# Layer 0's two frequency transforms in three products of high and low parts

## The edit

In layer 0, wave and conv take each operand in a high part (rounded to fp32r by ScalarE) and a low part (what is left, by VectorE) and add three products: high by high, high by low, low by high. The low parts overwrite the float32 operands, so layer 1 loads its halves of both tables again. The casts stand in ScalarE's list ahead of panel KV's evacuation, in ZC 1 and in BC1 0; the subtractions stand in VectorE's list ahead of the weight subtraction of VS 0, in U 0 and in MA0 0. The edge table's cast and subtraction move to the first of these places. In layer 1 only the reloads change.

```diff
         merge = place("merge", [P, 2, 2, W])
         glu = place("glu", [P, 2, W], F32, at_gate)
+        glu_lo = place("glu_lo", [P, 2, W], F32R, at_gate)
...
         taps_f = place("taps_f", [P, 2, W])
+        wave_hi = place("wave_hi", [P, 2, W], F32R, at_taps)
+        at_wave = cursor[0]
         wave_f = place("wave_f", [P, 2, W])
+        wave_lo = place("wave_lo", [P, 2, W], F32R, at_wave)
+        at_to = cursor[0]
         to_f = place("to_f", [P, 2, 2, P])
+        to_lo = place("to_lo", [P, 2, 2, P], F32R, at_to)
+        at_from = cursor[0]
         from_f = place("from_f", [P, 2, 2, P])
+        from_lo = place("from_lo", [P, 2, 2, P], F32R, at_from)
...
         v = place("v", [P, 3, 2, HD])
+        from_hi = place("from_hi", [P, 2, 2, P], F32R, at_k)
...
+        at_pair = at_branch + 4 * WT * 2 * (P + CHUNK)
+        glu_hi = place("glu_hi", [P, 2, W], F32R, at_pair)
+        to_hi = place("to_hi", [P, 2, 2, P], F32R, at_pair + 8 * W)
...
                 16: ((from_f, from_waves, from_f_loaded),),
-                UNITS_OF[1, "Q"][0]: ((conv_w[0:BLOCK], conv_taps[1], conv_w_loaded),),
+                UNITS_OF[1, "Q"][0]: ((conv_w[0:BLOCK], conv_taps[1], conv_w_loaded),
+                                      (to_f[:, OWN], to_waves[:, OWN], to_f_loaded), (from_f[:, OWN], from_waves[:, OWN], from_f_loaded)),
...
+                elif kind == "wave" and L == 0:
+                    pe.wait_ge(to_split, 1)
+                    pe.wait_ge(glu_split, 1)
+                    for t in (OWN, PREV):
+                        for n, (a, b) in enumerate(((to_hi, glu_hi), (to_hi, glu_lo), (to_lo, glu_hi))):
+                            mm = nc.tensor.matmul(bank, a[:, t, key[1], :], b[:, t, :], start=t == OWN and n == 0, stop=t == PREV and n == 2)
+                    mm.then_inc(finished, 1)
                 elif kind == "wave":
+                    pe.wait_ge(to_f_loaded, 32)
                     for t in (OWN, PREV):
-                        if L and t == PREV:
+                        if t == PREV:
                             pe.wait_ge(edge_split, 1)
                             mm = nc.tensor.matmul(bank, edge_t[:, key[1], :], edge[:], start=False, stop=True)
                             continue
...
+                elif kind == "conv" and L == 0:
+                    t = key[1]
+                    pe.wait_ge(from_split, 1)
+                    pe.wait_ge(wave_split, 1)
+                    for part in (RE, IM):
+                        for n, (a, b) in enumerate(((from_hi, wave_hi), (from_hi, wave_lo), (from_lo, wave_hi))):
+                            mm = nc.tensor.matmul(bank, a[:, t, part, :], b[:, part, :], start=part == RE and n == 0, stop=part == IM and n == 2)
+                    mm.then_inc(finished, 1)
                 elif kind == "conv":
                     t = key[1]
                     pe.wait_ge(wave_made[L], 1)
-                    pe.wait_ge(from_f_loaded, 16)
+                    pe.wait_ge(from_f_loaded, 32)
                     for part in (RE, IM):
                         mm = nc.tensor.matmul(bank, from_f[:, t, part, :], wave_f[:, part, :], start=part == RE, stop=part == IM)
                     mm.then_inc(finished, 1)
...
+            def cast_to():
+
+                nc.scalar.copy(to_hi[:], to_f[:]).then_inc(to_cast, 1)
+
+            def cast_glu():
+
+                for t in (OWN, PREV):
+                    act.wait_ge(*halo_ready(0, "GA", t))
+                nc.scalar.copy(glu_hi[:], glu[:]).then_inc(glu_cast, 1)
+
+            def cast_waves():
+
+                act.wait_ge(wave_made[0], 1)
+                nc.scalar.copy(wave_hi[:], wave_f[:]).then_inc(wave_cast, 1)
+
+            def cast_from():
+
+                act.wait_ge(from_f_loaded, 16)
+                nc.scalar.copy(from_hi[:], from_f[:]).then_inc(from_cast, 1)
...
                     if L == 0 and key == ("GB", 1):
                         cast_taps(L)
+                    if L == 0 and key == ("KV", 0):
+                        cast_edge_table()
+                        cast_to()
+                        cast_glu()
                     if L == 0 and key == ("ZC", 1):
-                        cast_edge_table()
+                        cast_waves()
+                    if L == 0 and key == ("BC1", 0):
+                        cast_from()
                     if L and key == ("KV", 0):
                         cast_edge()
...
+            def split_to():
+
+                dve.wait_ge(to_cast, 1)
+                tt(to_lo[:], to_f[:], to_hi[:].bitcast(F32), ALU.subtract).then_inc(to_split, 1)
+
+            def split_glu():
+
+                dve.wait_ge(glu_cast, 1)
+                tt(glu_lo[:], glu[:], glu_hi[:].bitcast(F32), ALU.subtract).then_inc(glu_split, 1)
+
+            def split_waves():
+
+                dve.wait_ge(wave_cast, 1)
+                tt(wave_lo[:], wave_f[:], wave_hi[:].bitcast(F32), ALU.subtract).then_inc(wave_split, 1)
+
+            def split_from():
+
+                dve.wait_ge(from_cast, 1)
+                tt(from_lo[:], from_f[:], from_hi[:].bitcast(F32), ALU.subtract).then_inc(from_split, 1)
...
                     urgent(L, key)
                     if L == 0 and key == ("GA", 1):
                         split_taps(L)
+                    if L == 0 and key == ("VS", 0):
+                        split_edge_table()
+                        dve.drain()
+                        split_to()
+                        split_glu()
                     if L == 0 and key == ("U", 0):
-                        split_edge_table()
+                        split_waves()
+                    if L == 0 and key == ("MA0", 0):
+                        split_from()
                     if L and key == ("KV", 0):
                         split_edge()
```

More of the change, by code:

```diff
@@ L265, in hybrid_block @@
         cross = place("cross", [P, 2, W], F32, at_sg)
+        at_taps = cursor[0]
         taps_f = place("taps_f", [P, 2, W])
+        wave_hi = place("wave_hi", [P, 2, W], F32R, at_taps)
+        at_wave = cursor[0]
         wave_f = place("wave_f", [P, 2, W])
+        wave_lo = place("wave_lo", [P, 2, W], F32R, at_wave)
+        at_to = cursor[0]
         to_f = place("to_f", [P, 2, 2, P])
+        to_lo = place("to_lo", [P, 2, 2, P], F32R, at_to)
+        at_from = cursor[0]
         from_f = place("from_f", [P, 2, 2, P])
+        from_lo = place("from_lo", [P, 2, 2, P], F32R, at_from)
         at_qk = cursor[0]
@@ L275, in hybrid_block @@
         pool_t = place("pool_t", [P, WT, TOKENS], F32, at_q)
+        at_k = cursor[0]
         k_t = place("k_t", [P, 2 * P])
         v = place("v", [P, 3, 2, HD])
+        from_hi = place("from_hi", [P, 2, 2, P], F32R, at_k)
         sq_qk = place("sq_qk", [P, 2, HEADS, HD], F32, at_branch)
@@ L338, in hybrid_block @@
         edge_t_hi, edge_hi, edge_split = sem("edge_t_hi"), sem("edge_hi"), sem("edge_split")
+        to_cast, to_split, from_cast, from_split = sem("to_cast"), sem("to_split"), sem("from_cast"), sem("from_split")
+        glu_cast, glu_split, wave_cast, wave_split = sem("glu_cast"), sem("glu_split"), sem("wave_cast"), sem("wave_split")
         d_var, d_root, d_normed, d_squashed = by_layer("d_var"), by_layer("d_root"), by_layer("d_normed"), by_layer("d_squashed")
```

## The program it belongs to

```python
def conformer_conv(a, b, conv_w, conv_b, ln_g, ln_b):
    h = a * jax.nn.sigmoid(b)
    C = h.shape[-1]
    h = lax.conv_general_dilated(h, conv_w[:, None, :].astype(h.dtype), window_strides=(1,),
                                 padding=[(CONV_WIDTH - 1, 0)],
                                 dimension_numbers=('NWC', 'WIO', 'NWC'),
                                 feature_group_count=C) + conv_b
    h = layer_norm(h, ln_g, ln_b)
    return jax.nn.silu(h)
```

## Baseline

| | busy us | share of the span |
|---|---|---|
| TensorE (PE) | 430.5 | 98% |
| VectorE (DVE) | 359.1 | 81% |
| ScalarE (ACT) | 309.3 | 70% |

### Its profile

One profiled execution on the slowest core, in us unless ns is written; L12 is line 12 of the kernel. 1 busy time (PEld: TensorE's weight loads), 2 busy tenths in 40 slices (PEclk: granted clock), 3 DMA queues, 4 the chain that ended last, 5 costly groups with the idle time before them and its releaser, 6 DMA issues. The chain is left out here.

```text
span 440.6 us, 5465 instructions; the slowest of 8 cores (439.1 to 440.6 us)
## 1 busy us (share of the span) xinstructions
PE 430.5 (98%) x2040; PEld 351.3 (80%) x2040; DVE 359.1 (81%) x351; ACT 309.3 (70%) x351; POOL 57.0 (13%) x57
## 2 busy tenths in 40 slices
PE   6999999999999999999999999999999999999997
PEld 5788978888888777788888887888878887788785
DVE  2576499858796747679998788968999999989996
ACT  3678952985596657287656566997789897879850
POOL 2001300000000310507489300000000000000000
PEclk9899999999999999999999999999999999999999
DMA  7999985876455745459987566576689999999901
GB/s 160 321 351 316 340 289 193 252 256 234 174 177 201 242 165 187 155 214 303 307 278 257 195 226 242 203 281 244 234 275 321 336 348 332 329 329 329 345 15 48
DMA packets 16970, 110.18 MB, mean 250 GB/s; under 512 B 2160, under 2 KB 2544, under 8 KB 4272
## 3 DMA queue, kind: packets, MB, share of 16 engines
q1 hardware_dynamic: 16800, 108.46, 72.2%
q10 hardware_dynamic: 144, 1.38, 1.0%
HBM read 109.30 MB, written 0.52 MB: 249 GB/s over the span
## 5 line engine op out<-in xcount | busy, mean ns | idle before, releaser
L997 DVE TENSOR_TENSOR wlo<-raw,whi 128x2048 fp32r<-128x2048 f32 (+1 forms) x99 | 226.7, 2314 | 14.1 <-ACT whi L714 10.7
L714 ACT CAST whi<-raw 128x2048 fp32r<-128x2048 f32 x97 | 184.1, 1916 | 16.4 <-PE psum L543 11.0
L543 PE MATMUL psum<-whi,act_t 128*128 128x512 f32 (+1 forms) x752 | 185.2, 391 | 0.9 <-DVE act_t L1022 0.9
L543 PEld LDWEIGHTS psum<-whi,act_t 128*128 128x128 f32 x752 | 135.9, 189 | 29.3 <-issue 2.6
L543 PE MATMUL psum<-wlo,act_t 128*128 128x512 f32 (+1 forms) x376 | 97.4, 386 | 1.0 <-DVE wlo L997 1.0
L543 PEld LDWEIGHTS psum<-wlo,act_t 128*128 128x128 f32 x376 | 69.4, 189 | 15.8 <-DVE wlo L997 1.9
L543 PE MATMUL psum<-whi,fold_t 128*128 128x512 f32 (+1 forms) x160 | 41.8, 384 | 0.0
L543 PE MATMUL psum<-wlo,fold_t 128*128 128x512 f32 (+1 forms) x160 | 41.8, 384 | 0.0
L543 PE MATMUL psum<-whi,branch_t 128*128 128x512 f32 x160 | 40.8, 401 | 0.0
L735 ACT COPY fold_lo<-psum 64x512 f32<-64x512 f32 x28 | 16.1, 576 | 30.8 <-PE psum L543 30.7
L997 DVE TENSOR_TENSOR fold<-psum,fold_lo 64x512 f32<-64x512 f32 x28 | 19.4, 695 | 21.2 <-ACT fold_lo L735 20.8
(11 more groups left out here) (158 smaller groups left out, 343.2 us busy)
## 6 DMA issues: line engine op xcount, KB each, us to landing
raw<-wstream SPq DMA_DIRECT2D x97, 1024.0 KB, 7.5
rowb<-rows SPq DMA_DIRECT2D x1, 1344.0 KB, 16.3
rowb<-rows ACTq DMA_DIRECT2D x1, 1344.0 KB, 8.8
raw<-wstream SPq DMA_DIRECT2D x2, 512.0 KB, 6.5
band<-bands SPq DMA_DIRECT2D x1, 640.0 KB, 9.7
xs<-x_own SPq DMA_DIRECT2D x2, 256.0 KB, 6.7
xs<-x_prev SPq DMA_DIRECT2D x2, 256.0 KB, 9.2
sguw<-sgu_wt SPq DMA_DIRECT2D x1, 512.0 KB, 13.9
```

Source lines behind the costliest of these rows:

```text
L543: mm = nc.tensor.matmul(panel_bank(L, name, t)[:, 0:width], side, weights[part][:, k, :], start=part == HI and kk == 0 and n == 0, stop=pa ...
L714: nc.scalar.copy(his[slot][:], raws[slot_of(u)][:]).then_inc(hi_made, 1)
L997: return nc.vector.tensor_tensor(out_, a, b, op)
```

## Measured

Run time went up by 2.4%.

The kernel after took 453.62 us (median of 5 runs, 451.7 to 454.5), the kernel before 442.87 us beside it. The ratio is 1.0242, 95% interval 1.0229 to 1.0255: slower by 10.7 us, above the forecast range.

The account below looks back on a forecast made before the run. The prediction took TensorE to bound the kernel and summed 442.8 - 1.8 (products) + 8.0 (standing still) + 1.7 (low clock) = 450.7 us. It forecast 450.5 us, 8 times in 10 between 447.5 and 452.5, slower by over 0.2% at 0.94.

Parts of the forecast that it names:

- TensorE bounds the kernel, so its standing still adds to the time: Whole kernel: TensorE is busy 98% of the span, fully between 40 and 220 us, so lengthening its stream lengthens the kernel.
- The wait is made by order, not by work: Forward transform: splits stand behind ScalarE's casts and squares, VectorE's sums and a weight subtraction, so begin at 59.5 us or later.
- The wait is 8 us: Forward transform: TensorE arrives at 56.4 us, the low part is ready at 64.4 us, about 8 us standing still.
- The low clock costs 1.7 us: Behind the forward transform's standstill: granted clock falls as after an earlier gap, to 0.60 then 0.55, costing about 1.7 us.
- The products save 1.8 us: Layer 0, four products in each transform: each takes 0.64 us in place of 0.86, saving 1.8 us over eight.
- The sum: Whole kernel: 442.8 us before, less 1.8 for products, plus 8.0 standing still and 1.7 low clock, gives 450.7 us.
- The strongest other side: Splits ready when TensorE arrives, VectorE running further ahead than read: only 1.8 us saved, 441.0 us; faster given 0.04.

## Looking back

### Why the prediction was right in its direction and short in its size

The forecast was 450.5 us, between 447.5 and 452.5, and the kernel took 453.62 us. The cause of the measured 10.7 us is one wait: TensorE stood still for 10.6 us on the slowest core, 8.3 us on the one that waited least, until VectorE had made the low part of the gated rows for the forward transform. With every operation kept and only the places in the lists of VectorE and ScalarE moved ahead, the kernel took 442.08 us, 1.0 us less than the kernel before beside it, with no such wait. With VectorE's three subtractions alone moved up by one unit it took 443.93 us (ratio 1.0019, against the change's 1.0242).

- **TensorE bounds the kernel, so its standing still adds to the time.** Right. Its busy time was 430.5 us before and 431.0 us after, the span of the slowest core 440.6 and 452.2 us. No wait behind 70 us became shorter: on the slowest core 1.6 us for weight parts and 0.4 us for rows, as before.
- **The wait is made by order, not by work.** Right, and with the chain that the prediction named: casts ahead of the squares, VectorE idle for the squares, sums, a clearing, a weight subtraction, and only then the splits. The Trainium skill (Trainium Architecture — The Big Picture, Inside one NeuronCore) says that each engine has an instruction stream of its own and that the engines synchronize through semaphores alone. The trace agrees: ScalarE had glu's high part at 56.65 us, and VectorE, idle, stayed behind the squares until 60.21 us, since the splits stood behind them.
- **The wait is 8 us.** This term was too small, and it is the step that failed. The prediction took the low part to be ready at 64.4 us and TensorE to come at 56.4 us, both from core 0 alone, though the time is the slowest core's. In the trace after, the chain is rigid: from the start of the weight cast that waits for its DMA to the end of glu_lo it is 63.93 - 44.78 = 19.15 us on core 0, 67.08 - 47.94 = 19.14 us on core 6, and 19.14 to 19.18 us on all eight. With the cast of before on core 0 it gives 45.41 + 19.15 = 64.6 us, so the chain itself was sized within 0.2 us; what was missed is that its start differs by core. There the same cast began between 44.73 and 48.11 us, with no effect on the time. The rows of before for cores 0 and 4, ScalarE's cast and TensorE's first load of the forward transform:

```profile
45.41 1.92 ACT L714 CAST whi<-raw 128x2048 fp32r<-128x2048 f32 x1 [0.64 <-DMA raw<-wstream]
56.36 0.41 PEld L591 LDWEIGHTS psum<-glu,to_f 128*128 128x128 f32 x2
```

```profile
48.11 1.91 ACT L714 CAST whi<-raw 128x2048 fp32r<-128x2048 f32 x1 [2.56 <-DMA raw<-wstream]
56.23 0.41 PEld L591 LDWEIGHTS psum<-glu,to_f 128*128 128x128 f32 x2
```

The wait is the cast's start + 19.1 us - TensorE's arrival: 8.2 us for core 0 and 11.0 us for core 4. (In the profiled execution after, core 0 waited 9.0 us, as TensorE came to the transform 1.7 us earlier there.) The change put the arrival of a weight unit on the path, and what sets a core's end is when its low part is ready. After, the two latest casts (48.25 us on core 2, 47.94 us on core 6) belong to the two longest spans, both 452.2 us, and the earliest (44.56 us on core 3) to the shortest, 448.0 us. The spread of the spans grew from 1.5 us (439.1 to 440.6) to 4.2 us.

- **The low clock costs 1.7 us.** Right in kind, too small in size. With TensorE still, the granted clock went to 0.50, the 1.2 GHz level, from about 59 to 72 us; the 12 passes came every 0.427 us in place of 0.227, 12 x 0.20 = 2.4 us, and the unit behind them lost 0.2 us more. (Over the eight cores the 12 passes took 4.1 to 4.9 us by the loads, and 2.7 us with everything placed early.) With TensorE kept at work on other passes through the wait, the clock stayed at 1.00 and the kernel took 452.16 us, 1.9 us less than the change by the ratios; the intervals of the two touch, so the size rests on the traces. The Trainium skill (TensorE: Matmul & The Clock Gate, "Wait — 56ns, not 53.3ns?") gives 426.7 ns from start to start for 512 columns at 1.2 GHz, and the trace agrees with 0.427 us. At 2.4 GHz it gives 215.7 ns; the passes here came every 227 ns, and the measurement decides.
- **The products save 1.8 us.** Right in direction, too large. The pass was taken as a window of 10 us divided by its 47 matmuls, 0.213 us, but that window, 80 to 90 us, holds four transposes of 128 columns, which take 0.36 us together. The passes of the back transform come every 0.227 us (six in 186.11 - 184.75 = 1.36 us on core 6), so one product saves 0.86 - 0.68 = 0.18 us, eight save 1.44 us. With the back transform alone in three products the kernel was 0.8 us faster (ratio 0.9981), against 0.72 us by this count. The forward half was no saving in the change: at the low clock its passes come to 12 x 0.427 = 5.1 us, against 8 x 0.43 = 3.4 us of float32 passes.
- **The sum.** On the slowest core after: 10.6 of waiting, 2.6 of low clock, -1.4 of passes, 11.8 us. Its span grew from 439.3 to 452.2 us, 12.9 us; the remaining 1.1 us is that it came to this stage 1.1 us later in that execution (its loads of the low part of weight unit VS 0, the last ahead of the transform, began at 54.46 us, at 53.39 before). The runs don't show why; over the cores of the kernel before, these loads began between 53.11 and 54.54 us. With that the account closes. The medians of the slowest cores differ by 10.7 us, less than for this one core, since in the kernel before another core was the slowest.
- **The strongest other side**, splits ready in time and 441.0 us, was wrong for the change but is about what the work gives when placed early: 442.08 us beside 443.08.

### What to carry to other kernels

Price added work by where it stands in each engine's list: find what the engine waits for just ahead of that place, and whether the bounding engine comes by before. Where a chain begins at something that differs between cores, such as a transfer's arrival, work out for every core when the chain ends and take the latest. For the time of a pass, take the distance of two neighbouring starts, not a window divided by a count that mixes sizes.

### What the runs showed that was not expected

- A weight unit's arrival that differed by 3.4 us between cores (casts from 44.73 to 48.11 us) did not show in the time before, as the spans lay within 1.5 us. The DMA engines were busy throughout this stage (share 0.96 to 1.06 from 54 to 64 us in the trace after).
- With everything placed early, TensorE still waited up to 1.1 us for the turned keys, 18 us behind the start of VectorE's sums of heads: glu's cast of 1.05 us still stood ahead of ScalarE's squares. With the back transform alone, and no added cast there, one core yet waited 1.6 us for them, so the added casts are not the only source of such a wait.
- At full clock a pass of high or low parts of 512 columns took 0.227 us from start to start, at half clock 0.427 us: less than twice as long.
